# Two transformer layers on one core: norm weights folded into the modulation, x formed by GpSimd, and a skewed order of the token tiles at the stage boundaries

## The chip, the core and the metric

The kernel runs on one core of a Trainium2 chip. A core has five engines with their own instruction streams: TensorE (PE, matrix products; PEld in the profile is its loading of weights), VectorE (DVE), ScalarE (ACT), GpSimd (POOL) and SyncE (SP), which here only issues DMAs. They share an SBUF of 128 partitions; TensorE writes into PSUM, in eight banks of 128 x 512 fp32. An engine carries out its instructions in program order, and waits on semaphores that others raise. The metric is the device time of one execution in microseconds (us), the median of several runs.

## The reference

Two layers over 256 tokens of width 1024, fp32 throughout. Layer 0: attention, then a dense gated feed-forward (width 2816). Layer 1: a gated linear recurrence, then a top-2-of-8 mixture of experts (width 3584 each). Each of the four sub-layers is modulated by columns that depend on a vector c, and closed by a layer norm (the first line is layer_norm's; y is what the sub-layer makes of u):

```python
    return ((xf - mu) * lax.rsqrt(var + LN_EPS) * g.astype(jnp.float32) + b.astype(jnp.float32)).astype(x.dtype)
...
    mods = jnp.einsum('bd,ldm->lbm', jax.nn.silu(c), ada_w) + ada_b[:, None, :]
    for i in range(DEPTH):
        shift_m, scale_m, gate_m, shift_f, scale_f, gate_f = jnp.split(mods[i][:, None, :], 6, axis=-1)
...
        u = x * (1.0 + scale_m) + shift_m
...
        x = layer_norm(ALPHA * x + (1.0 + gate_m) * y, ln_g[i, 0], ln_b[i, 0])
        u = x * (1.0 + scale_f) + shift_f
...
        x = layer_norm(ALPHA * x + (1.0 + gate_f) * y, ln_g[i, 1], ln_b[i, 1])
```

## The kernel before

**Tiles.** The 256 tokens are two tiles t of 128, tokens on the partitions: x_t and y_t are 128 x 2 x 1024. For a product the left operand must have the feature on the partitions, so TensorE turns x_t by transposes of 128 x 128, four to a bank (turn_x, L899, transposes at L885). ScalarE empties each such bank into big_a with a scale and a shift for each partition, the modulation columns modc (split_left, L550, L555), and rounds big_a into l_hi (L561); VectorE makes the rest l_lo = big_a - l_hi (left_low, L1341).

**Products in three passes.** A weight part of 128 x 2048 (1 MB) comes by DMA from SyncE's queue into one of six slots raw. ScalarE rounds it into one of four buffers w_hi (L530; L522 in the experts), VectorE makes w_lo = raw - w_hi (low_part, L1287). A product of one token tile with 512 columns takes two parts: 8 slices of k, each w_hi by l_hi, w_lo by l_hi, w_hi by l_lo (L837 to L839), 24 matmuls in all. A part's buffer is freed by the matmuls of tile 1.

**ada units.** The modulation columns are silu(c) times ada_w, 24 units of 512 columns (12 a layer) of two parts each. They make no wide product: VectorE accumulates eight slices with ccol as scalar into y_t (ada_part, L1301 and L1307), TensorE adds over the partitions with four small matmuls (add_partitions, L888, L895), and VectorE reads the columns out with the bias (ada_read, L1317). They are strewn into the stream of parts by hand (plan_stream, L80): SyncE loads in that order, and VectorE carries out the ada parts which stand ahead of a weight part right before it makes this part's w_lo (before_experts, L1320). Units 10 to 21 stand in the feed-forward, two a group, and 22 and 23 in the recurrence's products. A call `splits.ahead(unit, more)` says how far ScalarE or VectorE works ahead at this point: up to `more` parts beyond the unit named.

**The stages.** Everything is written out by hand, one program an engine. In the order of TensorE: the products q, k, v; eight attention heads; the output products "wo" of attention (four, in the banks Y_B); norm 0; the dense feed-forward in six groups of 512 columns (the last of 256), each gate, up, the turn of h, down; norm 1; the eight products "rec" of the recurrence for both tiles, of which the first four (q and forget gate) are turned (turn_stage, L1057, and VectorE's copies L1553); the recurrence's small matmuls; its output products "rwo"; norm 2; the router; the experts; norm 3 and the output.

**A stage boundary.** norm (L1357), for both tiles one after the other on VectorE, once all four banks of a tile are there: two multiplies by the gate row (L1374), the residual with ALPHA x_t (L1382), statistics (L1386, L1388, L1390), (y - mean) g_row (L1392); ScalarE takes the square root (deviation, L590); VectorE the reciprocal (L1398) and x_t = y / deviation + b_row (L1400). Here x_t is at once the input of the next sub-layer and what the next norm's residual reads. TensorE turns tile 0, then tile 1, and begins with the first product of the next stage (turn_x_and_start, L908). g_row and b_row are loaded by broadcast DMAs from ScalarE's queue (load_ln_rows, L586). At norm 1 TensorE has done the last down of both tiles before it turns anything.

GpSimd makes constants at the start (L474 to L495) and one iota, and is idle else.

## Time and profile before

| what | value |
|---|---|
| median of 3 runs | 1670.72 us (1670.25 to 1672.18) |
| span of the profiled execution | 1671.7 us |
| VectorE busy | 1321.5 us (79%) |
| ScalarE busy | 1006.8 us (60%) |
| GpSimd busy | 3.6 us |
| w_lo on VectorE, 128 x 2048 (L1287) | 403 of 2.29 us |
| w_hi on ScalarE, 128 x 2048 (L522) | 336 of 1.92 us |
| ada slice on VectorE (L1307) | 168 of 0.75 us |
| moved by DMA | 482.67 MB, 289 GB/s on average |

The page of the profile describes one execution of its own, whose span is 1671.7 us. All moments below are microseconds of this span. "Waits" and "idle before" name who released an engine; the share of busy time is an average over stages with different limits.

### The profile page before, as it was taken

The numbers are of one execution on the slowest core, as the hardware profiler recorded it, in microseconds if no ns is written. First come the engines' busy times: TensorE is split into PE (matmuls) and PEld (weight loads), VectorE is DVE, ScalarE is ACT, GpSimd is POOL, SyncE is SP. The second block draws the span as 40 slices with busy tenths as digits, with TensorE's granted clock in tenths as the row PEclk, the third lists the DMA queues.
The fourth block names the chain that finished last, engine by engine and source line by source line (L and its number), as shares of the span: only waits on it lengthen the run. The fifth ranks groups of instructions, "written<-read, shape, count | busy, mean of one in ns | idle before, by whom it ended". The sixth has DMA issues, their size and how long they took to land.

```text
span 1671.7 us, 19291 instructions
## 1 busy us (share of the span) xinstructions
PE 1528.4 (91%) x7077; PEld 1251.2 (75%) x7077; DVE 1321.5 (79%) x1202; ACT 1006.8 (60%) x917; POOL 3.6 (0%) x33
## 2 busy tenths in 40 slices
PE   2896799998798778999999999999999999999994
PEld 2685678887676667887887887887887887887882
DVE  6875778776866677888888888888888888888885
ACT  1544434343447337776777776777776776776771
POOL 0000000000000000000000000000000000000000
PEclk9997899999799779999999999999999999999997
DMA  9881487876555135999999999999999999999980
GB/s 353 302 322 56 149 299 280 303 265 239 175 199 188 45 125 206 358 362 346 350 359 325 360 368 331 355 360 323 362 356 334 363 356 343 350 362 336 357 302 27
DMA packets 211964, 482.67 MB, mean 289 GB/s; under 512 B 8812, under 2 KB 10892, under 8 KB 211876
## 3 DMA queue, kind: packets, MB, share of 16 engines
q1 hardware_dynamic: 209124, 476.15, 79.1%
q10 hardware_dynamic: 2752, 5.28, 0.9%
q8 instruction: 64, 1.05, 0.3%
q14 instruction: 24, 0.20, 0.0%
HBM read 480.35 MB, written 1.05 MB: 288 GB/s over the span
## 4 chain that ended last, share of the span: by engine, by line
PE 79%; DVE 12%; ACT 5%; issue 2%; DMA 1%; SPq 0%; DVEq 0%; ACTq 0%
PE bank L837 24%; PE bank L839 23%; PE bank L838 23%; DVE w_lo L1287 3%; DVE y_t L1307 3%; PE bank L885 2%; PE bank L1157 2%; ACT w_hi L530 1%; PE bank L1171 1%; ACT big_a L555 1%; ACT w_hi L522 1%; DMA raw<-in_ada_w 1%; DVE x_t L1400 0%; PE bank L1136 0%; PE bank L1010 0%
## 5 line engine op out<-in xcount | busy, mean ns | idle before, releaser
L1287 DVE TENSOR_TENSOR w_lo<-raw,w_hi 128x2048 fp32r<-128x2048 f32 (+1 forms) x407 | 919.2, 2279 | 140.0 <-ACT w_hi L522 109.8
L522 ACT ACTIVATE w_hi<-raw 128x2048 fp32r<-128x2048 f32 x336 | 641.9, 1917 | 185.1 <-PE bank L839 183.6
L837 PE MATMUL bank<-w_hi,l_hi 128*128 128x512 f32 (+1 forms) x1376 | 547.7, 398 | 20.4 <-DVE w_lo L1287 9.4
L839 PE MATMUL bank<-w_hi,l_lo 128*128 128x512 f32 (+1 forms) x1376 | 536.8, 390 | 0.0
L838 PE MATMUL bank<-w_lo,l_hi 128*128 128x512 f32 (+1 forms) x1376 | 536.6, 390 | 0.0
L837 PEld LDWEIGHTS bank<-w_hi,l_hi 128*128 128x128 f32 x1376 | 262.0, 190 | 74.8 <-issue 18.7
L839 PEld LDWEIGHTS bank<-w_hi,l_lo 128*128 128x128 f32 x1376 | 261.3, 190 | 54.8
L838 PEld LDWEIGHTS bank<-w_lo,l_hi 128*128 128x128 f32 x1376 | 262.0, 190 | 50.6 <-issue 0.2
L837 PE MATMUL bank<-w_hi,hf_hi 128*128 128x512 f32 x536 | 212.2, 396 | 0.0
L839 PE MATMUL bank<-w_hi,hf_lo 128*128 128x512 f32 x536 | 208.6, 389 | 0.0
L838 PE MATMUL bank<-w_lo,hf_hi 128*128 128x512 f32 x536 | 208.6, 389 | 0.0
L530 ACT ACTIVATE w_hi<-raw 128x2048 fp32r<-128x2048 f32 (+1 forms) x71 | 130.9, 1863 | 54.1 <-PE bank L839 48.2
L1307 DVE SCALAR_TENSOR_TENSOR y_t<-raw,ccol,y_t 128x512 f32<-128x512 f32 x168 | 126.3, 752 | 5.5
L838 PEld LDWEIGHTS bank<-w_lo,hf_hi 128*128 128x128 f32 x536 | 100.7, 188 | 22.7 <-issue 2.2
L837 PEld LDWEIGHTS bank<-w_hi,hf_hi 128*128 128x128 f32 x536 | 100.6, 188 | 22.7 <-issue 1.9
L839 PEld LDWEIGHTS bank<-w_hi,hf_lo 128*128 128x128 f32 x536 | 100.6, 188 | 21.0
L662 ACT ACTIVATE hf_hi<-bank 128x512 fp32r<-128x512 f32 (+1 forms) x68 | 39.9, 587 | 78.2 <-PE bank L1010 65.7
L1524 DVE TENSOR_TENSOR hf_lo<-bank,hf_hi 128x512 fp32r<-128x512 f32 (+1 forms) x68 | 46.1, 678 | 26.3 <-ACT hf_hi L662 26.3
L580 ACT ACTIVATE tok<-bank 128x512 f32<-128x512 f32 x36 | 21.1, 595 | 68.9 <-PE bank L839 61.1
L885 PE MATMUL bank<-ident,tok 128*128 128x128 f32 x320 | 50.9, 288 | 12.7 <-DVE tok L1620 7.9
L885 PEld LDWEIGHTS bank<-ident,tok 128*128 128x128 f32 x320 | 41.5, 148 | 23.0 <-DVE tok L1620 8.5
L761 ACT ACTIVATE big_a<-bank,modc 128x128 f32<-128x128 f32 x72 | 27.1, 457 | 49.9 <-PE bank L1157 49.9
(210 smaller groups left out, 786.9 us busy)
## 6 DMA issues: line engine op xcount, KB each, us to landing
raw<-in_moe_w_gate SPq DMA_DIRECT2D x112, 1024.0 KB, 7.3
raw<-in_moe_w_up SPq DMA_DIRECT2D x112, 1024.0 KB, 7.3
raw<-in_moe_w_down SPq DMA_DIRECT2D x112, 1024.0 KB, 6.4
raw<-in_ada_w SPq DMA_DIRECT2D x48, 1024.0 KB, 6.3
raw<-in_rec_w_in SPq DMA_DIRECT2D x16, 1024.0 KB, 6.3
raw<-in_attn_w_in SPq DMA_DIRECT2D x12, 1024.0 KB, 5.9
raw<-in_ffn_w_down SPq DMA_DIRECT2D x11, 1024.0 KB, 4.8
raw<-in_ffn_w_gate SPq DMA_DIRECT2D x10, 1024.0 KB, 5.2
```

Of the source, the lines that this page charges most:

```text
L522: act.activation(w_hi[:, m % SPLITS, :], raw[:, raw_i % SLOTS, :], ACT.Copy).then_inc(hi_ready, 1)
L530: act.activation(w_hi[:, m % SPLITS, 0:n], raw[:, i % SLOTS, 0:n], ACT.Copy).then_inc(hi_ready, 1)
L662: act.activation(hf_hi[:, 0:width // P, :].rearrange("p k s -> p (k s)"), TURN_B[:, 0:width], ACT.Copy).then_inc(ready, 1)
L761: ins = act.activation(temp_flat[:, k * P:(k + 1) * P], SMALL_B[:, j * P:(j + 1) * P], ACT.Identity, scale=modc[:, 1, 4 * KD + k:4 * KD + ...
L837: pe.matmul(dst, hi, w_hi_k, start=start, stop=False)
L838: pe.matmul(dst, hi, w_lo_k, start=False, stop=False)
L839: return pe.matmul(dst, lo, w_hi_k, start=False, stop=stop)
L885: ins = pe.transpose(dst[:, j * P:(j + 1) * P], ins_of(j), ident[:])
L1157: ins = pe.matmul(SMALL_B[:, j * P:(j + 1) * P], x_t[:, t, k * P:(k + 1) * P], pick[:, bass.ds(e * SEQ + t * P, P)], start=(t == 0), stop= ...
L1287: dve.tensor_tensor(w_lo[:, m % SPLITS, 0:n], raw[:, raw_i % SLOTS, 0:n], w_hi[:, m % SPLITS, 0:n].bitcast(F32), ALU.subtract).then_inc(ra ...
L1307: ins = dve.scalar_tensor_tensor(out=dst, in0=w[:, k, :], scalar=ccol[:, kk:kk + 1], in1=dst, op0=ALU.mult, op1=ALU.add)
L1524: dve.tensor_tensor(hf_lo[:, 0:width // P, :].rearrange("p k s -> p (k s)"), TURN_B[:, 0:width], hf_hi[:, 0:width // P, :].rearrange("p k ...
```

## The change

**Fold.** x is no longer needed whole for the next sub-layer. The columns of ln_g and ln_b are loaded too (two small DMAs from SyncE's queue, one more transpose and copy), and fold(stage, layer, vec) makes from them modf: scale = g (1 + scale), shift = b (1 + scale) + shift, three small VectorE instructions, once for each of the three inner norms. The norm's last steps on VectorE become one, normalized(): x_t = (y - mean) / deviation in one tensor_scalar, without g_row and b_row. ScalarE modulates with modf (modulate_folded).

**The whole x on GpSimd.** x_t g_row + b_row, which the next residual needs, is made by GpSimd in place, after TensorE has turned the tile (whole_x): two passes of 128 x 1024 a tile, six tiles in all, twelve passes. The third time it goes to another place (x_last). GpSimd also takes over VectorE's four memsets ahead of the experts. g_row and b_row get memory of their own, and their DMAs from ScalarE's queue are issued later.

**Skew.** norm() is cut into gated, residual, variance, normalized, which are called for each tile apart, with w_lo in between. "wo" and "rwo" compute both columns of tile 0 first, then those of tile 1, and TensorE turns tile 0 of the normalized x between the halves of the last product (half_product). In the first group of the feed-forward tile 1 is turned in the middle of up of tile 0. In the last group the order is up(0), gate(1), gate row, down(0), up(1), turns, down(1); tile 0 is turned ahead of down(1). The recurrence takes its first four products in the order (0,0), (1,0), (0,1), (1,1), with tile 1 turned after the first.
**ada units.** The first feed-forward group has unit 10 alone, the last 19 alone; so four units, 20 to 23, stand in the recurrence, ahead of its units 2, 3, 4 and 5, where there were two, 22 and 23.

```diff
-ADA_IN_REC = 10 + 2 * len(FGROUPS)
...
+ADA_IN_FFN = [[10], [11, 12], [13, 14], [15, 16], [17, 18], [19]]
+ADA_IN_REC = 20
...
+REC_ITEMS = [(0, 0), (1, 0), (0, 1), (1, 1)] + [(u, t) for u in range(2, 8) for t in range(NT)]
...
     for g in range(len(FGROUPS)):
-        s += [("gate", g), ("ada", 10 + 2 * g), ("up", g), ("ada", 11 + 2 * g), ("down", g)]
-    s += [("rec", 0), ("ada", ADA_IN_REC), ("rec", 1), ("ada", ADA_IN_REC + 1)] + [("rec", n) for n in range(2, 8)]
-    return s + [("rwo", 0), ("rwo", 1)]
+        ada = [("ada", a) for a in ADA_IN_FFN[g]]
+        if g == 0:
+            s += [("gate", g), ("up", g)] + ada + [("down", g)]
+        else:
+            s += [("gate", g), ada[0], ("up", g)] + ada[1:] + [("down", g)]
+    s += [("rec", 0), ("rec", 1)]
+    for n in range(4):
+        s += [("ada", ADA_IN_REC + n), ("rec", n + 2)]
+    return s + [("rec", 6), ("rec", 7), ("rwo", 0), ("rwo", 1)]
...
+            def whole_x(stage, turned):
+                pool.wait_ge(ln_rows, 32 * (stage + 1))
+                for t in range(NT):
+                    pool.wait_ge(pair_full, turned[t])
+                    step(pool.tensor_tensor(x_t[:, t, :], x_t[:, t, :], g_row, ALU.mult))
+                    settled()
+                    pool.tensor_tensor(x_t[:, t, :], x_t[:, t, :], b_row, ALU.add).then_inc(x_whole, 1)
+            whole_x(0, (PAIR_AT["mod1"] + 2, PAIR_AT["mod1"] + 4))
+            whole_x(1, (PAIR_AT["mod2a"] + 2, PAIR_AT["mod2b"] + 2))
...
+            step(pool.memset(y_t[:], 0.0))
+            settled()
+            pool.memset(ye, 0.0).then_inc(zeros_ready, 1)
...
+                step(pool.tensor_tensor(x_last[:, t, :], x_t[:, t, :], g_row, ALU.mult))
+                settled()
+                pool.tensor_tensor(x_last[:, t, :], x_last[:, t, :], b_row, ALU.add).then_inc(x_whole, 1)
...
+            def modulate_folded(stage, t, split=True):
+                act.wait_ge(mod_folded, stage + 1)
+                for half in range(2):
+                    split_left(t, half, lambda k: dict(func=ACT.Identity, scale=modf[:, stage, 0, k:k + 1],
+                                                       bias=modf[:, stage, 1, k:k + 1]), split)
...
-            splits.ahead(("wo", 1))
-            modulate(0, 3, stage=0)
...
-            act.wait_ge(x_ready, NT)
-            load_ln_rows(0, 1)
+            splits.ahead(("wo", 1), 0)
+            sqrt_table()
+            splits.ahead(("wo", 1), 1)
+            deviation(0, 0)
+            splits.ahead(("wo", 1), 2)
+            modulate_folded(0, 0)
...
+            def half_product(dst, unit, t, h, n=W):
+                if unit in LEFTS:
+                    pe.wait_ge(l_lo_ready, 4 * LEFTS.index(unit) + 2 * t + h + 1)
+                if t == 0:
+                    pe.wait_ge(raw_used, RAW_AT[unit, h] + 1)
+                ins = wide_part(dst, l_hi, l_lo, t, SPLIT_AT[unit, h], h, n)
+                if t == NT - 1 and h == 0:
+                    ins.then_inc(firsts_used, 1)
...
             for u in range(2):
-                for t in range(NT):
-                    product(Y_B[2 * t + u], ("wo", u), t).then_inc(y_full, 1)
-            turn_x_and_start(1, ("gate", 0)).then_inc(gate_full, 1)
-            pe.wait_ge(pair_free, PAIR_AT["gate_row1"])
+                product(Y_B[u], ("wo", u), 0).then_inc(y_full, 1)
+            product(Y_B[2], ("wo", 0), 1).then_inc(y_full, 1)
+            half_product(Y_B[3], ("wo", 1), 1, 0)
+            turn_x(1, [0])
+            half_product(Y_B[3], ("wo", 1), 1, 1).then_inc(y_full, 1)
...
+            gate(0, 0)
+            half_product(UP_B, ("up", 0), 0, 0)
+            pe.wait_ge(ada_cols_read, 10)
+            turn_x(1, [1])
+            half_product(UP_B, ("up", 0), 0, 1).then_inc(up_full, 1)
...
+            gate(last_g, 0)
+            down(last_g - 1, 1)
+            add_partitions(ADA_IN_FFN[last_g][0])
+            up(last_g, 0)
+            gate(last_g, 1)
+            turn_h(last_g, 0)
             pe.wait_ge(silu_ready, steps)
             gate_row_product(1)
-            down(len(FGROUPS) - 1, 1)
-            turn_x_and_start(2, ("rec", 0)).then_inc(pair_full, 1)
-            pair[0] += 1
+            down(last_g, 0)
+            pe.wait_ge(pair_free, PAIR_AT["gate_row1"] + 2)
+            up(last_g, 1)
+            turn_h(last_g, 1)
+            turn_x(2, [0])
+            down(last_g, 1)
...
+            for i, (u, t) in enumerate(REC_ITEMS):
+                product(claim(), ("rec", u), t).then_inc(pair_full, 1)
+                if i == 0:
+                    turn_x(2, [1])
+                if 1 <= i <= 4 * NT:
+                    turn_stage(i - 1)
+                if i in (3, 5, 7, 9):
+                    add_partitions(ADA_IN_REC + (i - 3) // 2)
...
+            def fold(stage, layer, vec):
+                dve.wait_ge(ada_cols_read, layer * ADA_UNITS + 2 * vec + 4)
+                sources = modc[:, layer, (vec + 1) * KD:(vec + 2) * KD], modc[:, layer, vec * KD:(vec + 1) * KD]
+                step(dve.tensor_tensor(modf[:, stage, 0, :], lnc[:, 0, stage, :], sources[0], ALU.mult))
+                step(dve.tensor_tensor(modf[:, stage, 1, :], lnc[:, 1, stage, :], sources[0], ALU.mult))
+                settled()
+                dve.tensor_tensor(modf[:, stage, 1, :], modf[:, stage, 1, :], sources[1], ALU.add).then_inc(mod_folded, 1)
...
+            def normalized(stage, t):
+                st = stat[:, t, :]
+                dve.wait_ge(std_ready, NT * stage + t + 1)
+                step(dve.reciprocal(st[:, 15:16], st[:, 14:15]))
+                settled()
+                dve.tensor_scalar(x_t[:, t, :], y_t[:, t, :], st[:, 12:13], st[:, 15:16], ALU.subtract, ALU.mult)\
+                   .then_inc(z_ready, 1)
...
+            splits.ahead(("wo", 1), 0)
+            gated(0, 0)
+            residual(0, 0)
+            variance(0)
+            splits.ahead(("wo", 1), 1)
+            normalized(0, 0)
             splits.ahead(("wo", 1), 2)
-            norm(0)
-            left_lows(4, [1])
+            gated(0, 1)
+            left_lows(4, [0])
+            residual(0, 1)
+            variance(1)
+            splits.ahead(("wo", 1), 3)
+            normalized(0, 1)
+            splits.ahead(("wo", 1), 4)
...
             ada_read(ADA_IN_REC - 1)
-            norm(1)
-            splits.ahead(("down", len(FGROUPS) - 1), 2)
+            gated(1, 0)
+            residual(1, 0)
+            make_h(last_g, 1)
+            variance(0)
+            turned_low(NT * last_g + 2, width, hf_hi_ready, hf_ready)
+            normalized(1, 0)
+            splits.ahead(("down", last_g), 2)
+            left_lows(8, [0])
+            gated(1, 1)
+            residual(1, 1)
+            variance(1)
+            splits.ahead(("rec", 1), 0)
...
             for i in range(4 * NT):
-                u, t = i // NT, i % NT
-                splits.ahead(("rec", u), 2)
+                u, t = REC_ITEMS[i]
+                if i < 4:
+                    splits.ahead(("rec", 1), max(0, i - 1))
+                else:
+                    splits.ahead(("rec", u), 2)
                 dve.wait_ge(recturn_full, i + 1)
                 dst = (big_a if u < 2 else buf_b)[:, u % 2 * 4:u % 2 * 4 + 4, t * P:(t + 1) * P]
                 dve.tensor_copy(dst, TURN_B[:].rearrange("p (k s) -> p k s", k=4)).then_inc(recturn_read, 1)
-                if i == 2 * NT:
-                    ada_read(DEPTH * ADA_UNITS - 1)
...
+            ada_read(DEPTH * ADA_UNITS - 1)
+            fold(2, 1, 3)
...
+            make_diag(2)
             left_lows(12)
-            dve.wait_ge(o_gated, NT)
-            make_diag(2)
...
-            dve.wait_ge(x_ready, 3 * NT)
-            step(dve.memset(y_t[:], 0.0))
-            step(dve.memset(pick[:, NE * SEQ:(NE + 1) * SEQ], 0.0))
-            step(dve.memset(put_all[:, 0:SEQ], 0.0))
-            dve.memset(ye, 0.0).then_inc(zeros_ready, 1)
+            normalized(2, 1)
             splits.ahead(("rwo", 1))
...
+    nc = bacc.Bacc("TRN2", target_bir_lowering=False, num_devices=1, dynamic_dma_scratch_size=1024)
```

VectorE's order, attention to feed-forward, before (L1374 to L1400 are norm, the l_lo are those of the modulated x, L1301 and L1307 are an ada unit):

```order
L1374 TENSOR_TENSOR y_t<-bank,tok 128x512 x2
L1382 SCALAR_TENSOR_TENSOR y_t<-x_t,y_t 128x1024
L1386 BN_STATS stat<-y_t 128x6 x2
L1388 BN_AGGR stat<-stat 128x2
L1390 TENSOR_SCALAR stat<-stat 128x1
L1392 SCALAR_TENSOR_TENSOR y_t<-y_t,stat,tok 128x1024
L1341 TENSOR_TENSOR l_lo<-big_a,l_hi 128x4x128 x2
L1398 RECIPROCAL stat<-stat 128x1
L1400 SCALAR_TENSOR_TENSOR x_t<-y_t,stat,tok 128x1024
L1341 TENSOR_TENSOR l_lo<-big_a,l_hi 128x4x128 x2
L1301 TENSOR_SCALAR y_t<-raw,ccol 128x512
L1307 SCALAR_TENSOR_TENSOR y_t<-raw,ccol,y_t 128x512 x7
```

After (L1454 gated, L1467 residual, L1474 to L1478 variance, L1483 and L1485 normalized, L1366 is w_lo):

```order
L1366 TENSOR_TENSOR w_lo<-raw,w_hi 128x2048
L1483 RECIPROCAL stat<-stat 128x1
L1485 TENSOR_SCALAR x_t<-y_t,stat 128x1024
L1366 TENSOR_TENSOR w_lo<-raw,w_hi 128x2048
L1454 TENSOR_TENSOR y_t<-bank,tok 128x512 x2
L1420 TENSOR_TENSOR l_lo<-big_a,l_hi 128x4x128 x2
L1467 SCALAR_TENSOR_TENSOR y_t<-x_t,y_t 128x1024
L1474 BN_STATS stat<-y_t 128x6 x2
L1476 BN_AGGR stat<-stat 128x2
L1478 TENSOR_SCALAR stat<-stat 128x1
L1366 TENSOR_TENSOR w_lo<-raw,w_hi 128x2048
L1483 RECIPROCAL stat<-stat 128x1
```

Each tile's normalizing step now has one w_lo ahead of it, tile 1's multiply stands ahead of the l_lo of tile 0, and the ada unit is gone from this place.

VectorE's order in the recurrence's products, before (L1553 copies what TensorE has turned, L1301 to L1317 are an ada unit, `arena` is the forget gate's copy):

```order
L1553 COPY big_a<-bank 128x4x128 x2
L1301 TENSOR_SCALAR y_t<-raw,ccol 128x512
L1307 SCALAR_TENSOR_TENSOR y_t<-raw,ccol,y_t 128x512 x3
L1317 TENSOR_TENSOR modc<-bank,bias_c 128x4
L1307 SCALAR_TENSOR_TENSOR y_t<-raw,ccol,y_t 128x512 x4
L1287 TENSOR_TENSOR w_lo<-raw,w_hi 128x2048 x2
L1553 COPY big_a<-bank 128x4x128 x2
L1287 TENSOR_TENSOR w_lo<-raw,w_hi 128x2048 x2
```

After (L1689 the copy, L1380 to L1396 an ada unit):

```order
L1689 COPY big_a<-bank 128x4x128
L1380 TENSOR_SCALAR y_t<-raw,ccol 128x512
L1386 SCALAR_TENSOR_TENSOR y_t<-raw,ccol,y_t 128x512 x3
L1396 TENSOR_TENSOR modc<-bank,bias_c 128x4
L1386 SCALAR_TENSOR_TENSOR y_t<-raw,ccol,y_t 128x512 x4
L1366 TENSOR_TENSOR w_lo<-raw,w_hi 128x2048 x2
L1689 COPY arena<-bank 128x4x128 x2
L1380 TENSOR_SCALAR y_t<-raw,ccol 128x512
L1386 SCALAR_TENSOR_TENSOR y_t<-raw,ccol,y_t 128x512 x3
L1396 TENSOR_TENSOR modc<-bank,bias_c 128x4
L1386 SCALAR_TENSOR_TENSOR y_t<-raw,ccol,y_t 128x512 x4
```

An ada unit stands between a copy and a w_lo once in the upper piece and twice in the lower, the second time after the first copy pair of the forget gate.

TensorE's order at the end of "wo", before (L885 turns x_t, of both tiles):

```order
L837 MATMUL bank<-w_hi,l_hi 128x512
L838 MATMUL bank<-w_lo,l_hi 128x512
L839 MATMUL bank<-w_hi,l_lo 128x512
L885 MATMUL bank<-ident,x_t 128x128 x16
L837 MATMUL bank<-w_hi,l_hi 128x512
L838 MATMUL bank<-w_lo,l_hi 128x512
L839 MATMUL bank<-w_hi,l_lo 128x512
```

After (L949 turns x_t of tile 0, L898 to L900 are the three passes):

```order
L898 MATMUL bank<-w_hi,l_hi 128x512
L899 MATMUL bank<-w_lo,l_hi 128x512
L900 MATMUL bank<-w_hi,l_lo 128x512
L949 MATMUL bank<-ident,x_t 128x128 x8
L898 MATMUL bank<-w_hi,l_hi 128x512
L899 MATMUL bank<-w_lo,l_hi 128x512
L900 MATMUL bank<-w_hi,l_lo 128x512
```

The turn of tile 0 has moved ahead of the last twelve matmuls of "wo", and tile 1's is elsewhere.

## Rows read from the trace of the kernel before

**Rows 1.** The page: busy time of each engine, share of the span, instructions.

```profile
PE 1528.4 (91%) x7077; PEld 1251.2 (75%) x7077; DVE 1321.5 (79%) x1202; ACT 1006.8 (60%) x917; POOL 3.6 (0%) x33
```

**Rows 2.** Stretches: length, busy us (instructions) by engine, PEclk, DMA share, GB/s.

```profile
383.67:444.47 60.80, 46.03 (x235) 39.35 (x233) 47.07 (x63) 26.47 (x39) 0.00 (x0) 0.80 0.56 196
...
637.89:1640.00 1002.11, 995.22 (x4554) 814.61 (x4555) 849.77 (x501) 735.09 (x545) 0.00 (x0) 1.00 0.94 343
```

**Rows 3.** Waits of TensorE: line waited for: us in total, times, longest.

```profile
PE bank L885 <- DVE x_t L1400: 21.0, 4, 7.0
```

**Rows 4.** Timeline, TensorE, attention to feed-forward: start, us, engine, line, operation.

```profile
167.59 0.50 PE L837 MATMUL bank<-w_hi,l_hi 128*128 128x512 f32 x1 [0.93 <-DVE l_lo L1506]
...
189.25 0.39 PE L839 MATMUL bank<-w_hi,l_lo 128*128 128x512 f32 x1
...
200.14 0.45 PE L885 MATMUL bank<-ident,x_t 128*128 128x128 f32 x1 [6.97 <-DVE x_t L1400]
...
202.31 0.63 PE L838 MATMUL bank<-w_lo,l_hi 128*128 128x512 f32 x1
202.74 0.59 PE L839 MATMUL bank<-w_hi,l_lo 128*128 128x512 f32 x1
...
239.54 0.48 PE L837 MATMUL bank<-w_hi,l_hi 128*128 128x512 f32 x1
```

**Rows 5.** Timeline, TensorE, between the layers.

```profile
383.67 0.36 PE L837 MATMUL bank<-w_hi,l_hi 128*128 128x256 f32 x1
...
429.65 0.45 PE L885 MATMUL bank<-ident,x_t 128*128 128x128 f32 x1 [6.15 <-DVE x_t L1400]
...
444.47 0.27 PE L885 MATMUL bank<-ident,tok 128*128 128x128 f32 x1
```

**Rows 6.** Timeline, TensorE, recurrence.

```profile
451.29 0.27 PE L885 MATMUL bank<-ident,tok 128*128 128x128 f32 x1
...
460.87 0.47 PE L837 MATMUL bank<-w_hi,l_hi 128*128 128x512 f32 x1 [1.18 <-DVE w_lo L1287]
...
484.53 0.48 PE L837 MATMUL bank<-w_hi,l_hi 128*128 128x512 f32 x1
...
497.87 0.50 PE L837 MATMUL bank<-w_hi,l_hi 128*128 128x512 f32 x1 [1.69 <-ACT tok L580]
```

**Rows 7.** Timeline at the start: SyncE's queue, then VectorE.

```profile
2.03 0.30 SPq L426 DMA_DIRECT2D tok<-in_ada_b  x1
...
43.97 0.69 DVE L1341 TENSOR_TENSOR l_lo<-big_a,l_hi 128x512 fp32r<-128x512 f32 x1 [1.36 <-ACT l_hi L561]
45.77 2.29 DVE L1287 TENSOR_TENSOR w_lo<-raw,w_hi 128x2048 fp32r<-128x2048 f32 x1 [1.11 <-ACT w_hi L530]
```

**Rows 8.** Timeline, VectorE, tile 0 of the first norm.

```profile
184.34 0.69 DVE L1374 TENSOR_TENSOR y_t<-bank,tok 128x512 f32<-128x512 f32 x1 [1.23 <-PE bank L839]
...
188.56 0.15 DVE L1390 TENSOR_SCALAR stat<-stat 128x1 f32<-128x1 f32 x1
```

**Rows 9.** Timeline, VectorE, recurrence: around an ada unit, and the gate's arithmetic.

```profile
451.93 0.69 DVE L1553 COPY big_a<-bank 128x512 f32<-128x512 f32 x1 [5.22 <-PE bank L885]
...
458.44 2.29 DVE L1287 TENSOR_TENSOR w_lo<-raw,w_hi 128x2048 fp32r<-128x2048 f32 x1
...
494.16 1.23 DVE L1562 TENSOR_SCALAR arena<-arena 128x2048 f32<-128x2048 f32 x1
```

**Rows 10.** Timeline, ScalarE, the modulation of half a tile.

```profile
192.72 1.51 ACT L555 ACTIVATE big_a<-bank,modc 128x128 f32<-128x128 f32 x4 [2.27 <-PE bank L885]
```

**Rows 11.** Timeline, VectorE and TensorE, around the router.

```profile
609.41 0.28 DVE L1353 TENSOR_SCALAR tok<-ident,modc 128x128 f32<-128x128 f32 x1
...
609.77 0.45 PE L885 MATMUL bank<-ident,x_t 128*128 128x128 f32 x1
```

**Rows 12.** Timeline, GpSimd at the start; then VectorE's group L1382 by form.

```profile
3.11 0.41 POOL L488 TENSOR_SCALAR_AFFINE_SELECT tok<-ones 128x256 f32<-128x256 f32 x1
...
L1382 DVE SCALAR_TENSOR_TENSOR y_t<-x_t,y_t 128x1024 f32<-128x1024 f32 x8 | 9.8, 1225 | 0.7
```

330 lines of the change are left out of this document (196 added, 134 removed).

## The prediction, made before the changed kernel was run

> **What bounds the kernel now.** I read the page first: TensorE is busy 91% of the span, more than any other engine [rows 1]. The expert phase, 637.89 to 1640, has TensorE busy 995.2 of 1002.1 us at full clock [rows 2]: no norm lies there, and the change leaves its work alone. So what can be won lies before 618 us, in the places where TensorE waits. The view of the waits names them: transposes of x_t wait for the norm's last VectorE step, L1400, 21.0 us in four places and 7.0 at the longest [rows 3]. Whatever ends one of these holes earlier moves the whole rest forward, since TensorE bounds what follows.
>
> In place, between attention and feed-forward, the output products run from 167.59 to 189.64, tile 1 is turned at 200.14, and the second feed-forward group starts at 239.54 [rows 4]. Between the layers the last group starts at 383.67, tile 1 of x is turned at 429.65, and two products of the recurrence are done at 444.47 [rows 5]. TensorE is idle 14.8 of these 60.8 us, and its granted clock is 0.80 on average [rows 2].
>
> **The unit of work.** One product (24 wide matmuls, one token tile, 512 columns) takes about 5.45 us: the four products and four transposes (0.35 to 0.5 each) between 460.87 and 484.53 take 23.7 us, 11.85 a unit of two tiles [rows 6]. At the lower clock a matmul follows the last by 0.43 us (202.31 to 202.74) [rows 4], instead of 5.45 / 24 = 0.23.
>
> **1. Start.** Two more small DMAs stand ahead of the weights on SP's queue, 0.3 us each and a gap as that of 2.03: +0.7 [rows 7]. ScalarE forms the first two w_hi while it idles, so VectorE starts the first w_lo right behind the last l_lo, at 44.7 instead of 45.77: -1.1. TensorE waits for that w_lo, and what follows hangs on TensorE [rows 7]. I count -0.5 net (bounds -1.2 and +0.7).
>
> **2. Attention to feed-forward.** Both columns of tile 0 are now done first, from 167.59 on, at 178.6. VectorE's chain from the first multiply to a ready variance is 4.4 us (184.34 to 188.71) [rows 8]: 183.1. Ahead of the normalizing step it makes one w_lo, whose source ScalarE can only form when the third product's first half has freed a buffer (181.35 + 1.92 + 2.29 = 185.6); the step itself is a tensor_scalar from and to SBUF, half of L1562's 1.23 [rows 9], 0.65: 186.5. TensorE reaches the transposes at 186.85: no wait. The last half product ends at 190.65. VectorE then has tile 1's multiply (1.3) queued ahead of the first l_lo: 192.0 + 0.7, so TensorE waits 2.1 us. The first gate product ends at 198.2, half an up product waits 0.5 for w_lo, tile 1 is turned inside it, and gate of tile 1 waits 1.45 for its l_lo (ScalarE needs 1.5 us a half to modulate it [rows 10] and 0.6 to round it, and the product h stands ahead of l_lo on VectorE). Up of tile 1 starts at 212.5, one column sum fewer stands in this group, and the second group starts at 224.2 instead of 239.54: -15.3 (bounds -11, if the clock falls once for 3 us or one more w_lo comes late, and -17.5, if TensorE never waits).
>
> **3. Layer 0 to layer 1.** From gate of the last group (383.67, before's clock time) I lay out the new order: gate_row at 399.2, down of tile 0 to 403.8, its variance at 408.9. ScalarE has w_hi of a recurrence weight ahead of the deviation (409.9), so the normalized tile is there at 411.05 and TensorE, done at 407.5, waits 3.6. Down of tile 1 ends at 414.9. Ahead of l_lo VectorE has two w_lo (2.2 each): 416.1, a wait of 1.25. The first recurrence product ends at 421.65. Tile 1: l_lo, multiply, residual, statistics to 421.1, then two w_lo are queued ahead of the normalizing step: 426.35, so TensorE waits 4.75. The next product claims a bank only when ScalarE has emptied one (428.7), and ends at 434.2, against 444.47: -10.3. The waits of 3.6 and 4.75 are of the kind behind which the clock was low at 202.31; I charge 2 us for it (0 to 4). Net -8.3 (bounds -3 and -13).
>
> **4. Two ada units move into the recurrence.** This is where I expect the gain to be given back. VectorE needs 5.9 us for an ada unit (452.54 to 458.44, between the copy of 451.93 and the next w_lo) [rows 9]. Before, one unit stood between a copy and a w_lo there, and from its transpose at 451.29 to the product that needs the w_lo, 460.87, it was 9.6 us [rows 6], where TensorE had 6.8 of work. Now units 2, 3, 4 and 5 each have one. Unit 2 costs what it cost, less 1.0, as one column sum fewer stands behind. Units 3 and 4: from product to product but one 5.45 + 9.6 = 15.05 instead of 11.85: +3.2 each. Unit 5 stands behind the copy and the gate's arithmetic: the chain that ended at 497.87 [rows 6] becomes 5.9 longer, +5.9. The next wait, for the gate's logarithms, hangs on the same chain and moves with it. Sum +11.3, and 1.0 for a low clock behind a hole of 7 us (0 to 3). If VectorE worked ahead it would be 0; the order shows it doesn't. Bounds +4 and +15.
>
> **5. Router.** Tile 0 of the output product is normalized under tile 1's product. Tile 1's chain starts 0.4 later than before (601.3, the transposes lie ahead of it), takes 4.4 to the variance, then 1.65 for a diagonal, 0.85 for the step: 608.15 against the transposes at 609.77 [rows 11]. -1.6 (0 to -3). The diagonals for this norm's gate row move ahead of the l_lo; in return the first product waits for one l_lo where it waited for two, and I take these as cancelling. VectorE's four memsets go to GpSimd; nothing waited for them.
>
> **6. GpSimd's twelve passes over 128x1024.** Who waits for them: the residual of the next norm (far off) and a DMA. What they may hold up is VectorE. The trace has no such pass. GpSimd's own one-input row has 0.41 us for 256 columns, 1.6 for 1024; an upper bound is twice VectorE's two-input pass of 1.23, 2.5 us [rows 12]. If a VectorE instruction with two SBUF inputs waits for a running pass (nothing in the trace shows it), the passes push l_lo or w_lo: at 2.5 us 2.9 in part 2, 5.0 in part 3, 5.0 in the router's small instructions (passes from 611.4 to 621.4), 12.9 in all. Lower bound 0, without any hold. I take passes of 1.7, a little over the one-input row, which is the nearest: 0.1 + 2 x 1.7 + 1.8 (the last pass ends at 618.2, the router's instructions begin at 616.4) = 5.3.
>
> The Trainium skill speaks against this part: page "SBUF — State Buffer", section "Who interferes with whom", has a VectorE instruction with two SBUF inputs contend with a GpSimd instruction that reads SBUF, through a pair of ports held for a whole instruction. And "GPSIMD Engine Reference", section 3.1, times a two-input pass of 2048 fp32 at 4497 ns; an estimate by it is 2.25 us here, and the sum would be 6 us worse. No row here shows either.
>
> **Sum.** -0.5 - 15.3 - 8.3 + 12.3 - 1.6 + 5.3 = -8.1. The span of the profiled execution, 1671.7, is 1.0 above the median of 1670.72, inside the runs' own 1.9; against the median the forecast is 1662.6.
>
> **Rivals.**
> *A. The passes are long and hold VectorE* (2.5 us each): 12.9 instead of 5.3, 1670.2, no change. For it: nearly all of VectorE's work is w_lo with two SBUF inputs. Against: it needs the passes to win each time. The skill's rule above is this case; by its estimate 1669. 18%.
> *B. The recurrence stays free*: VectorE's program hides the ada units, 12.3 is not lost: 1650.3. Against it stands that 5.9 + 4.4 + 1.3 of VectorE work per unit already fill 11.6 of 11.9 us, and that the copies tie both engines. 10%.
> *C. Slower: the clock falls in the recurrence.* Each of four units has a hole of about 2.8 us. Should two of the four run at the lower clock, each takes 2 x 10.2 + 1.2 instead of 15.05, +7: 1676. It decides from 11.5 us of loss on, two units. Against: the hole of 1.18 us before 460.87 left the clock up, as the 0.47 of that matmul shows, against 0.63 at 202.31 [rows 4, 6]. 7%.
> *D. It doesn't do what it says*: the normalized tile 0 comes after TensorE ran dry at both boundaries, and half of 25.6 us stays: 1675. Against: 0.35 us of reserve at the first. 5%.
>
> **How the numbers follow.** Forecast 1662.6 at 55%; A 18, B 10, C 7, D 5; 5 lie between. 0.2% (3.3 us) is about what a measurement of this kernel can tell from no change: under 1667.4 is faster. That takes the forecast but for 0.03, B, and most of the rest: 0.68. Within: A and a part of the forecast's edge, 0.21. Slower: C, D, 0.11. The range 1652 to 1672 reaches from near B to past A and leaves out some 2 in 10; parts 2 to 4 alone give +-6.
>
> **What would show it.** In the changed profile: the second group's first gate product 15 us earlier; transposes of x_t behind waits of 0, 3.6 and 4.8 us; in the recurrence four products that wait for w_lo and column sums that wait for y_t, together 15 us, up from 5; GpSimd passes and their length, and w_lo over 2.29 us beside them. I am wrong if the recurrence from 444.47 to 511.44 (67 us) takes under 72 or over 84, or if w_lo beside a pass stretches.

## The result and the profile after

The changed kernel takes 1681.84 us (median of 7 runs, 1677.04 to 1683.93) against 1670.72 (7 runs): 1.0065 times the kernel before, 95% interval 1.005 to 1.008. Beside later experiments it came to 1.0062 (1.0039 to 1.0085). So the change makes the kernel 0.65% slower, 11 us, where 8 us less than before were forecast.

The page of the changed kernel, part 1 (answers to [rows 1]):

```profile
PE 1537.1 (91%) x7078; PEld 1256.0 (75%) x7078; DVE 1321.8 (79%) x1202; ACT 1007.1 (60%) x920; POOL 38.7 (2%) x49
```

GpSimd is now busy 38.7 us, TensorE 8.7 more than before. TensorE's waits (answers to [rows 3]; L949 are the transposes, L959 the column sums, L898 products, L1221 the router's count):

```profile
PE bank L959 <- DVE y_t L1386: 21.5, 7, 5.4
PE bank L949 <- DVE x_t L1485: 15.0, 3, 6.5
PE bank L898 <- DVE w_lo L1366: 10.6, 5, 6.7
...
PE bank L898 <- DVE l_lo L1420: 6.5, 2, 3.6
...
PE bank L1221 <- DVE arena L1798: 4.5, 1, 4.5
```

The transposes wait 15.0 us instead of 21.0. But 6.5 for l_lo and 4.5 in the router are new, and column sums wait 21.5 instead of 17.9.

To see where, I cut the span at seven moments of TensorE that exist in both kernels: the first product of "wo"; the turn of h that closes feed-forward group 0; the one that closes group 4; the turn behind the recurrence's fourth product; the first product of unit 6; the first of "rwo"; the first of the experts. They bound six stretches. In the changed profile, view of the stretches (columns as in [rows 2]):

```profile
168.56:230.69 62.13, 55.66 (x245) 45.22 (x246) 47.06 (x44) 29.35 (x37) 10.26 (x4) 0.95 0.57 194
230.69:374.89 144.20, 142.27 (x674) 118.70 (x673) 109.90 (x123) 53.42 (x40) 0.00 (x0) 1.00 0.82 286
374.89:447.07 72.18, 58.43 (x286) 47.92 (x285) 46.57 (x53) 31.02 (x44) 12.30 (x4) 0.88 0.44 152
447.07:518.30 71.23, 58.44 (x249) 47.36 (x248) 53.33 (x64) 27.91 (x24) 0.34 (x1) 0.88 0.71 249
518.30:582.55 64.25, 50.99 (x320) 41.27 (x321) 39.42 (x65) 34.33 (x64) 0.00 (x0) 0.85 0.33 115
582.55:648.28 65.73, 48.45 (x212) 38.67 (x211) 40.04 (x97) 27.77 (x55) 12.57 (x8) 0.79 0.20 66
```

The fourth stretch, the recurrence, in the kernel before:

```profile
457.22:511.44 54.22, 48.15 (x225) 39.19 (x224) 36.41 (x38) 27.24 (x24) 0.34 (x1) 1.00 0.56 192
```

Lengths in us, from the same rows of each kernel's profile. "Recurrence" is units 2 to 5; "intra" is units 6 and 7 and the recurrence's small matmuls; "router" is all from "rwo" to the experts. All experiments are told below:

| kernel | to group 0 | groups 1-4 | between layers | recurrence | intra | router | sum |
|---|---|---|---|---|---|---|---|
| before | 71.6 | 144.1 | 73.9 | 54.2 | 64.4 | 62.1 | 470.3 |
| changed | 62.1 | 144.2 | 72.2 | 71.2 | 64.3 | 65.7 | 479.7 |
| changed, second profile | 65.4 | 144.2 | 71.1 | 70.0 | 64.2 | 65.8 | 480.7 |
| no passes | 58.2 | 144.2 | 67.3 | 70.0 | 64.1 | 60.7 | 464.5 |
| late passes | 58.2 | 148.4 | 66.6 | 70.0 | 64.1 | 60.7 | 467.9 |
| one-input passes | 60.6 | 144.2 | 68.0 | 70.1 | 64.2 | 63.2 | 470.3 |
| two ada units back | 63.4 | 145.2 | 76.9 | 59.2 | 67.1 | 64.9 | 476.7 |
| ada units early | 61.4 | 144.2 | 70.7 | 53.6 | 63.7 | 65.5 | 459.0 |
| before, with four ada units | 65.8 | 144.2 | 66.3 | 70.0 | 64.9 | 62.4 | 473.5 |
| same, ada units early | 65.6 | 144.2 | 66.3 | 53.6 | 66.2 | 61.7 | 457.6 |
| filled holes | 65.6 | 144.2 | 71.8 | 66.8 | 68.4 | 65.0 | 481.9 |
| filled in recurrence alone | 61.9 | 144.2 | 70.3 | 66.8 | 65.5 | 64.9 | 473.6 |
| e_best | 59.7 | 144.2 | 67.1 | 53.6 | 63.8 | 60.3 | 448.6 |
| e_best2 | 58.2 | 144.2 | 61.3 | 53.6 | 63.5 | 60.1 | 440.9 |

Two profiles of the same kernel differ by up to 3.3 us in the first column and 1.3 in the others. What lies ahead of "wo" is left out: it took from 160.4 to 168.8 us in these profiles, by the attention heads, which ran at one or the other level of the clock in kernels with the same heads (a head's transposes took 0.90 us for three, or 0.55; the granted clock of this part was 0.93 to 1.00). The experts and the output behind them are left out too: 1033.8 us before and in the changed kernel, but from 1031.1 to 1039.0 in all these profiles, and I can't explain that spread. The medians are over such draws, and the sum column is the better scale for a part.

So the changed kernel wins 9.5 (and 6.2 in its second profile) to group 0 and 1.7 to 2.8 between the layers, loses 17.0 (15.8) in the recurrence and 3.7 in the router.

In place: TensorE at the first gate product, at the turn of tile 1 between the layers, and in the recurrence (answers to [rows 4 to 6]):

```profile
195.21 0.79 PE L898 MATMUL bank<-w_hi,l_hi 128*128 128x512 f32 x1 [3.60 <-DVE l_lo L1420]
...
424.02 0.48 PE L949 MATMUL bank<-ident,x_t 128*128 128x128 f32 x1 [6.49 <-DVE x_t L1485]
...
426.79 0.80 PE L898 MATMUL bank<-w_hi,l_hi 128*128 128x512 f32 x1 [0.80 <-ACT big_a L585]
...
448.60 0.24 PE L959 MATMUL bank<-ones,y_t 128*128 128x1 f32 x1 [0.94 <-DVE y_t L1386]
...
450.80 0.77 PE L898 MATMUL bank<-w_hi,l_hi 128*128 128x512 f32 x1 [1.18 <-DVE w_lo L1366]
...
483.87 0.51 PE L898 MATMUL bank<-w_hi,l_hi 128*128 128x512 f32 x1 [1.18 <-DVE w_lo L1366]
...
504.59 0.77 PE L898 MATMUL bank<-w_hi,l_hi 128*128 128x512 f32 x1 [0.36 <-DVE w_lo L1366]
```

VectorE at the end of the boundary and in the recurrence (answers to [rows 9]; L1689 is the copy, L1380 begins an ada unit):

```profile
441.79 0.69 DVE L1689 COPY big_a<-bank 128x512 f32<-128x512 f32 x1 [5.22 <-PE bank L949]
...
442.40 0.47 DVE L1380 TENSOR_SCALAR y_t<-raw,ccol 128x512 f32<-128x512 f32 x1
...
448.37 2.28 DVE L1366 TENSOR_TENSOR w_lo<-raw,w_hi 128x2048 fp32r<-128x2048 f32 x1
...
491.67 0.69 DVE L1689 COPY arena<-bank 128x512 f32<-128x512 f32 x1 [5.14 <-PE bank L949]
...
496.25 0.48 DVE L1380 TENSOR_SCALAR y_t<-raw,ccol 128x512 f32<-128x512 f32 x1
```

GpSimd's passes and memset, timeline of the changed kernel:

```profile
406.59 4.48 POOL L509 TENSOR_TENSOR x_t<-x_t,ln_row 128x1024 f32<-128x1024 f32 x1 [194.48 <-PE bank L949]
...
411.14 2.74 POOL L511 TENSOR_TENSOR x_t<-x_t,ln_row 128x1024 f32<-128x1024 f32 x1
...
616.68 1.82 POOL L522 MEMSET y_t<- 128x2048 f32 x1
...
621.90 2.35 POOL L530 TENSOR_TENSOR tok<-tok,ln_row 128x1024 f32<-128x1024 f32 x1
...
624.20 2.34 POOL L528 TENSOR_TENSOR tok<-x_t,ln_row 128x1024 f32<-128x1024 f32 x1
...
626.62 2.34 POOL L530 TENSOR_TENSOR tok<-tok,ln_row 128x1024 f32<-128x1024 f32 x1
```

VectorE's instructions beside them:

```profile
191.72 0.69 DVE L1454 TENSOR_TENSOR y_t<-bank,tok 128x512 f32<-128x512 f32 x1 [1.81 <-PE bank L900]
...
408.74 2.88 DVE L1420 TENSOR_TENSOR l_lo<-big_a,l_hi 128x512 fp32r<-128x512 f32 x1
...
616.03 2.28 DVE L1366 TENSOR_TENSOR w_lo<-raw,w_hi 128x2048 fp32r<-128x2048 f32 x1
...
624.45 0.16 DVE L1780 FIND_INDEX8 ridx<-arena 128x8 uint32<-128x8 f32 x1
...
624.53 2.03 DVE L1781 TENSOR_TENSOR arena<-arena 128x1 f32<-128x1 f32 x1
...
626.67 2.32 DVE L1785 TENSOR_SCALAR arena<-carry,arena 128x8 f32<-128x8 bf16 x1
```

This is what the prediction had as an assumption. The l_lo of 408.74 takes 2.88 us, where one took 0.69 [rows 7]: it ends when the pass of 406.59 has ended (411.07) and half a microsecond of its own has gone. That pass took 4.48, and not 2.35, as it waited itself for the w_lo that ended at 408.81; the next, issued at 411.14, waits for the l_lo and takes 2.74. In the router a 128x1 tensor_tensor takes 2.03, until the pass of 624.20 ends, and a tensor_scalar of 128x8 takes 2.32, the length of the pass of 626.62. The memset of 616.68 holds nothing: the w_lo beside it takes its 2.28. Nor are the two multiplies from PSUM at 191.72 (1.29 for both, beside passes to 192.17 and from 192.25 on) and the find_index at 624.45 held. A pass lasts 2.35 us when alone.

### The profile page after: what moved, and what is told of

Same layout as the page of the kernel before. It is cut to its first block, busy times and chain, and to the rows that moved or that the text cites. A ratio compares the mean times of both kernels' runs of the same rounds, so it can differ in the third digit from the quotient of the medians.

```text
span 1682.1 us, 19326 instructions
## 1 busy us (share of the span) xinstructions
PE 1537.1 (91%) x7078; PEld 1256.0 (75%) x7078; DVE 1321.8 (79%) x1202; ACT 1007.1 (60%) x920; POOL 38.7 (2%) x49
## 4 chain that ended last, share of the span: by engine, by line
PE 65%; DVE 7%; ACT 3%; issue 1%; DVEq 0%; ACTq 0%
PE bank L898 19%; PE bank L900 19%; PE bank L899 19%; PE bank L1235 2%; PE bank L949 2%; DVE w_lo L1366 2%; PE bank L1249 1%; DVE y_t L1386 1%; ACT w_hi L552 1%; ACT w_hi L560 1%; PE bank L1163 0%; ACT big_a L585 0%; PE bank L1171 0%; ACT arena L768 0%; DVE y_t L1843 0%
## 5 line engine op out<-in xcount | busy, mean ns | idle before, releaser
L1366 DVE TENSOR_TENSOR w_lo<-raw,w_hi 128x2048 fp32r<-128x2048 f32 (+1 forms) x407 | 918.9, 2277 | 129.5 <-ACT w_hi L552 103.9
L898 PE MATMUL bank<-w_hi,l_hi 128*128 128x512 f32 (+1 forms) x1376 | 550.8, 400 | 25.0 <-DVE w_lo L1366 10.6
L900 PE MATMUL bank<-w_hi,l_lo 128*128 128x512 f32 (+1 forms) x1376 | 539.7, 392 | 0.0
L898 PEld LDWEIGHTS bank<-w_hi,l_hi 128*128 128x128 f32 x1376 | 263.3, 191 | 80.5 <-issue 21.2
L900 PEld LDWEIGHTS bank<-w_hi,l_lo 128*128 128x128 f32 x1376 | 262.6, 191 | 55.7
L898 PE MATMUL bank<-w_hi,hf_hi 128*128 128x512 f32 x536 | 212.8, 397 | 0.4 <-DVE hf_lo L1636 0.4
L900 PE MATMUL bank<-w_hi,hf_lo 128*128 128x512 f32 x536 | 209.1, 390 | 0.0
L898 PEld LDWEIGHTS bank<-w_hi,hf_hi 128*128 128x128 f32 x536 | 101.1, 189 | 23.8 <-issue 1.9
L900 PEld LDWEIGHTS bank<-w_hi,hf_lo 128*128 128x128 f32 x536 | 100.9, 188 | 21.2
L696 ACT ACTIVATE hf_hi<-bank 128x512 fp32r<-128x512 f32 (+1 forms) x68 | 39.9, 587 | 65.7 <-PE bank L1064 53.2
L949 PE MATMUL bank<-ident,tok 128*128 128x128 f32 x320 | 51.2, 290 | 12.4 <-DVE tok L1756 7.9
L604 ACT ACTIVATE tok<-bank 128x512 f32<-128x512 f32 x36 | 20.9, 594 | 65.8 <-PE bank L900 57.2
L949 PEld LDWEIGHTS bank<-ident,tok 128*128 128x128 f32 x320 | 41.9, 150 | 22.7 <-DVE tok L1756 8.5
L819 ACT ACTIVATE big_a<-bank,modf 128x128 f32<-128x128 f32 x72 | 27.1, 456 | 50.2 <-PE bank L1235 50.2
```

The source lines that it names most:

```text
L696: act.activation(hf_hi[:, 0:width // P, :].rearrange("p k s -> p (k s)"), TURN_B[:, 0:width], ACT.Copy).then_inc(ready, 1)
L819: ins = act.activation(temp_flat[:, k * P:(k + 1) * P], SMALL_B[:, j * P:(j + 1) * P], ACT.Identity, scale=modf[:, 2, 0, k:k + 1], bias=mo ...
L898: pe.matmul(dst, hi, w_hi_k, start=start, stop=False)
L900: return pe.matmul(dst, lo, w_hi_k, start=False, stop=stop)
L949: ins = pe.transpose(dst[:, j * P:(j + 1) * P], ins_of(j), ident[:])
L1366: dve.tensor_tensor(w_lo[:, m % SPLITS, 0:n], raw[:, raw_i % SLOTS, 0:n], w_hi[:, m % SPLITS, 0:n].bitcast(F32), ALU.subtract).then_inc(ra ...
```

## The experiments

**1. Without the passes.** One pass over 128x1 a tile is left of the two over 128x1024 (shown for the inner norms; x_last the same), so the residuals use an unscaled x.

```diff
-                    step(pool.tensor_tensor(x_t[:, t, :], x_t[:, t, :], g_row, ALU.mult))
-                    settled()
-                    pool.tensor_tensor(x_t[:, t, :], x_t[:, t, :], b_row, ALU.add).then_inc(x_whole, 1)
+                    pool.tensor_tensor(x_t[:, t, 0:1], x_t[:, t, 0:1], g_row[:, 0:1], ALU.mult).then_inc(x_whole, 1)
```

> The changed kernel without GpSimd's passes: each tile's two passes over 128x1024 are one over 128x1, so x for the next residual is left unscaled (part of the computation is left out). Theory one (passes and VectorE exclude each other): in the changed kernel four places on TensorE's path carry their weight, 1.5 us of the 3.60 wait for l_lo, 1.4 of the 2.87 wait, about 3.9 on the turn of tile 1 between the layers, 3.9 in the router (wait for L1798 of 4.45 against 0.55). Together 10.7 us: about 1671, the router's wait back near 0.6, the l_lo waits near 2.1 and 1.5. Theory two (the loss is all in the moved ada units): nothing changes, 1680 to 1683. The recurrence's stretch stays about 17 us longer than before's by both.

1666.93 us, 0.9971 of before (0.996 to 0.9983), 4 below theory one. The sum falls by 15.3: 4.0 to group 0, 4.8 between the layers, 5.1 in the router, and 1.2 in the recurrence, which is no more than two profiles differ by. TensorE's timeline there:

```profile
190.79 0.59 PE L894 MATMUL bank<-w_hi,l_hi 128*128 128x512 f32 x1 [2.05 <-DVE l_lo L1416]
...
413.63 0.47 PE L945 MATMUL bank<-ident,x_t 128*128 128x128 f32 x1 [4.33 <-DVE x_t L1481]
...
614.95 0.28 PE L1217 MATMUL bank<-arena,before 128*128 128x8 f32 x1 [0.54 <-DVE arena L1794]
```

2.05 instead of 3.60 for l_lo, 4.33 instead of 6.49 for tile 1, 0.54 instead of 4.45 in the router. The passes cost 15 us, half as much again as theory one had added up. Without them, the rest of the change is 0.3% faster than the kernel before.

**2. Two ada units back in the feed-forward.** Not quite at their old places: unit 11 now stands behind down of the first group.

```diff
-ADA_IN_FFN = [[10], [11, 12], [13, 14], [15, 16], [17, 18], [19]]
-ADA_IN_REC = 20
+ADA_IN_FFN = [[10, 11], [12, 13], [14, 15], [16, 17], [18, 19], [20, 21]]
+ADA_IN_REC = 22
...
+            add_partitions(ADA_IN_REC - 1)
             down(last_g, 0)
```

> The changed kernel with two ada units in the recurrence, as in the kernel before, instead of four; units 11 and 21 go back to the feed-forward, behind down of the first group and ahead of down of the last. Theory one: units standing between a copy and a w_lo on VectorE make the recurrence 17 us longer than before (from the fourth product's end to the third unit from the end). With two the two late ones (ahead of units 4 and 5) cost nothing: 10 to 13 us less in the recurrence, of which 1 to 3 come back as a later down in the last feed-forward group: 1669 to 1673. Rival (it is the skewed order of the first four products, or the tile order, that makes the recurrence slow): the stretch stays within 3 us of the changed kernel's, 1679 or more.

1678.47, 1.0045 (1.0028 to 1.0062), 5 above the first theory's range and next to the rival's. The recurrence does fall to 59.2, by 12, so the rival's mechanism is not it. But 4.7 of it come back between the layers (unit 21 stands ahead of down), 1 in the groups, and 2.8 in the stretch behind, where no unit stands and other runs scatter as much. With the order on VectorE as it is, moving units mostly chooses where they are paid for.

**3. The ada units ahead of the copy.** The same instructions; on VectorE each unit of the recurrence stands ahead of the wait for the turn that it stood behind.

```diff
+                if i % 2:
+                    ada_early(ADA_IN_REC + i // 2)
                 dve.wait_ge(recturn_full, i + 1)
```

> The changed kernel, and in VectorE's program alone each ada unit of the recurrence stands ahead of the copy that it stood behind (made while VectorE waits for TensorE's turn). No instruction more or less. Theory one (the order on VectorE makes the holes, not the amount of work): the waits before the products of units 2 to 5 and the low clock behind them go, 12 to 16 us less: 1666 to 1670. Rival (VectorE is full in the recurrence: 11.6 of 11.9 us a unit): the waits move to other products, and under 5 us are won: 1677 or more.

1663.54, 0.9959 (0.9944 to 0.9975), 18 us less than the changed kernel and 2.5 below theory one's range. The recurrence takes 53.6, 0.6 less than in the kernel before, with twice its ada units. VectorE's timeline shows why:

```profile
425.45 0.69 DVE L1700 COPY big_a<-bank 128x512 f32<-128x512 f32 x1 [2.56 <-PE bank L949]
...
426.06 0.48 DVE L1380 TENSOR_SCALAR y_t<-raw,ccol 128x512 f32<-128x512 f32 x1
...
432.03 0.68 DVE L1700 COPY big_a<-bank 128x512 f32<-128x512 f32 x1
...
437.28 0.69 DVE L1700 COPY big_a<-bank 128x512 f32<-128x512 f32 x1 [2.37 <-PE bank L949]
```

The unit of 426.06 runs in the time that VectorE spent waiting in the changed kernel, the 5.22 us ahead of the copy of 441.79 above; the copy comes right behind it, and TensorE's waits for w_lo and for column sums between units 2 and 5 are gone. The same amount of work fits; it was its place in the queue.

**4. The passes elsewhere.** Stage 0 in feed-forward groups 1 and 2, stage 1 behind the last fold, stage 2 in the experts:

```diff
-            whole_x(0, (PAIR_AT["mod1"] + 2, PAIR_AT["mod1"] + 4))
-            whole_x(1, (PAIR_AT["mod2a"] + 2, PAIR_AT["mod2b"] + 2))
+            whole_x(0, ((silu_ready, NT + 1), (silu_ready, 2 * NT + 1)))
...
+            whole_x(1, ((mod_folded, 3), (mod_folded, 3)))
...
             for t in range(NT):
+                pool.wait_ge(moe_sems[0]["gate_full"], 2 + t)
```

> The changed kernel with GpSimd's passes put elsewhere: stage 0 in feed-forward groups 1 and 2, stage 1 behind the last fold (where VectorE waits 9.9 us for ScalarE), stage 2 inside the experts. All twelve are done. Theory one: as without passes, 1671, within 1 us of e_no_passes, since a w_lo pushed by 2.4 us is taken up by the parts made ahead. Rival (a pass costs wherever it stands, as the feed-forward and the experts have TensorE busy to 99%): 1676 to 1682.

1673.43, 1.0016 (1.0003 to 1.0029), 6.5 over the kernel without passes, not within 1. To group 0, between the layers and in the router the time is that without passes. A loss is new: groups 1 to 4 take 4.2 us more, where two passes together stood in one group. By the sum column the whole is 3.4 over the kernel without passes; the experts, where four passes stand now, took 1.6 more, which is inside that stretch's spread. Four slices of an ada unit in group 1, 3.1 us elsewhere, took 7.16 (timeline of VectorE; passes ran from 268.05 to 273.38):

```profile
267.56 7.16 DVE L1383 SCALAR_TENSOR_TENSOR y_t<-raw,ccol,y_t 128x512 f32<-128x512 f32 x4
```

**5. A pass with one input.** One of the four lines; the others are changed alike, and x is left unscaled.

```diff
-                    step(pool.tensor_tensor(x_t[:, t, :], x_t[:, t, :], g_row, ALU.mult))
+                    step(pool.tensor_scalar(x_t[:, t, :], x_t[:, t, :], 1.0, None, ALU.mult))
```

> The changed kernel with each GpSimd pass a tensor_scalar over the same 128x1024 (times 1.0, one SBUF input) instead of a tensor_tensor with two; x is left unscaled (part of the computation is changed). Theory one a (any GpSimd instruction that reads SBUF excludes VectorE's two-input ones): the passes are shorter, 1.6 us by four times the 0.41 us row, and VectorE's held instructions show up to 1.6 us more: 15 x 1.6 / 2.35 = 10 us of cost instead of 15, 1677. Theory one b (only GpSimd instructions with two inputs exclude): no VectorE instruction is held, 1667 as without passes.

1673.36, 1.0011 (0.9998 to 1.0024): between theory one a, 1677, and one b, 1667. A pass with one input is longer, 2.77 us, not shorter, and holds VectorE less. GpSimd's timeline, then VectorE's:

```profile
618.45 2.77 POOL L528 TENSOR_SCALAR tok<-x_t 128x1024 f32<-128x1024 f32 x1
```

```profile
618.54 0.97 DVE L1785 TENSOR_SCALAR arena<-carry,arena 128x8 f32<-128x8 bf16 x1
...
619.42 0.22 DVE L1786 TENSOR_SCALAR arena<-carry,arena 128x8 f32<-128x8 bf16 x1
...
619.56 0.14 DVE L1789 TENSOR_SCALAR arena<-arena 128x1 f32<-128x1 f32 x1
```

The tensor_scalar of 618.54 takes 0.97 instead of 2.32 (0.23 with no pass beside it), and its successors run while the pass goes on to 621.22. The whole costs 5.9 us (470.3 against 464.5) where the shorter two-input passes cost 15.3.

**6. The ada part alone, on the kernel before.**

```diff
-ADA_IN_REC = 10 + 2 * len(FGROUPS)
+ADA_IN_FFN = [[10], [11, 12], [13, 14], [15, 16], [17, 18], [19]]
+ADA_IN_REC = 20
```

> The kernel before with one part of the change alone: unit 10 alone in the first feed-forward group, 19 alone in the last, and four ada units in the recurrence, at the same places of the stream as in the changed kernel. No skew, no fold, no passes. Theory one: the stretch from the fourth recurrence product's end to unit 6 grows from 54.2 to about 71, the norm between the layers wins 2 to 4 from the missing unit: 1683 to 1687. Rival (the loss needs the new tile order of the first products): the stretch stays under 60, 1665 to 1672.

1677.31, 1.0044 (1.0031 to 1.0057), 6 below theory one's range, as the boundaries win more. The recurrence takes 70.0, so the loss there belongs to the units alone. Their absence at the boundaries wins 5.8 and 7.6. Against this row, the skew and the fold without passes win 7.6 to group 0 (a part of it perhaps by unit 10, which stands ahead of up here and behind it in the changed kernel) and 1.7 in the router; between the layers they win nothing (1.1 lost, inside two profiles' difference): there, all that the change won came from the unit taken away. No run parts the skew from the fold, or from the small changes beside them (the early w_hi, sqrt_table, the memsets, the DMA scratch).

**7. The same with early units:** the edit of 3 on this kernel, and for the first four copies VectorE makes w_lo only as far ahead as in the changed kernel (`splits.ahead`).

> The kernel before with only the ada part of the change (e_before4) and, on VectorE, each ada unit of the recurrence ahead of the copy instead of behind it. No skew, no fold, no GpSimd passes. Theory one: e_before4 keeps its gains from the units taken away at the boundaries (-5.9 and -7.6 in its trace), and the recurrence's +15.8 goes: the stretch from the fourth product's end to unit 6 takes 53 to 55 us, and the whole 1656 to 1660. So most of what e_best wins over the kernel before would need neither the skew nor the fold. Rival (the early order works only with the changed order of the first four products): the recurrence keeps 5 us or more, 1662 or later.

1659.41, 0.9925 (0.9911 to 0.9938), as expected. Some 70% of what the next kernel wins needs no skew, no fold and no GpSimd.

**8. Both corrections, e_best.** Experiment 3, and the passes as in 4, but stage 0 with one pass in each of groups 1 to 4:

```diff
+                    g = 1 + 2 * t + q
+                    pool.wait_ge(raw_used, RAW_AT[SPLIT[SPLIT_AT[("down", g), 1] + 2]] + 1)
+                    ins = pool.tensor_tensor(x_t[:, t, :], x_t[:, t, :], row, ALU.add if q else ALU.mult)
```

> The changed kernel with both corrections: ada units ahead of the copies on VectorE (e_early), and all twelve GpSimd passes where VectorE has room (stage 0: one pass in each of the feed-forward groups 1 to 4, behind a w_lo after which VectorE waits; stage 1 behind the last fold; stage 2 in the experts). By the stretches measured so far the parts add: -3.9 attention to feed-forward, -4.8 between the layers, -5.1 in the router, -17.7 in the recurrence, and 0 to +2 in the feed-forward groups: 1650 to 1653, some 20 us under the kernel before. If the two losses share a cause, only the larger is won: 1662.

1653.7, 0.9895 (0.988 to 0.9909), 0.7 above the range. The groups are back at 144.2: a single pass in each costs nothing there. Stretch by stretch the causes add: 31.5 us by the stretches won one by one, 31.1 measured in the sum column. The medians give less, 28 us where the two corrections won 15 and 18 alone; of the missing 5, 2.7 may lie in the experts (1036.6 us in this profile, 1033.8 in the changed kernel's), and the rest is open.

**9. Tile 1's step ahead of the w_lo, e_best2.**

```diff
-            splits.ahead(("rec", 1), 0)
             normalized(1, 1)
+            splits.ahead(("rec", 1), 0)
```

> e_best with one pair of VectorE's steps swapped between the layers: the normalizing step of tile 1 stands ahead of the two w_lo of the recurrence's unit 1 instead of behind them. In e_best TensorE waits 4.3 us for that tile and the two w_lo take 4.5. Theory one: the tile is turned 3.5 us earlier, the next product then waits up to 1 us for its w_lo: 2 to 3.5 us less, 1650 to 1652. Rival (ScalarE's modulation and the bank set the product's start anyway, the wait moves to the w_lo): within 1 us of e_best, 1653 to 1654.

1650.24, 0.986 (0.9841 to 0.988), 1.4% under the kernel before, the fastest measured; about half of that is experiment 7's. TensorE between the layers in e_best:

```profile
416.11 1.97 PE L957 MATMUL bank<-ident,x_t 128*128 128x128 f32 x8 [4.32 <-DVE x_t L1502]
```

and in e_best2:

```profile
412.01 0.33 PE L957 MATMUL bank<-ident,x_t 128*128 128x128 f32 x1 [0.29 <-DVE x_t L1502]
...
414.32 0.50 PE L906 MATMUL bank<-w_hi,l_hi 128*128 128x512 f32 x1 [0.80 <-ACT big_a L597]
```

TensorE waits 0.29 for tile 1 instead of 4.32 in e_best, and the product behind it goes at full clock throughout (5.6 us to its turn instead of 7.0 in e_best), which the expectation had not counted: 5.7 won between the layers.

**10. Holes filled.** Matmuls that nobody reads, in TensorE's holes:

```diff
+                    fill(22 if i == 9 else 3, Y_B[3])
                     add_partitions(ADA_IN_REC + (i - 3) // 2)
...
+                if i in (4, 6, 8):
+                    fill(5, Y_B[3])
                 product(claim(), ("rec", u), t).then_inc(pair_full, 1)
...
+                    fill(27, Y_B[0])
                     turn_x(2, [1])
```

> The changed kernel with matmuls that nobody reads (128x512, into a bank that is free) in TensorE's holes: 14 ahead of the turn of tile 0 between the layers, 27 ahead of that of tile 1, and in the recurrence 3 ahead of a column sum (22 ahead of the last) and 5 ahead of the product behind it. At full clock they take 0.23 us each and fill the holes, no more. Theory one (TensorE's low clock follows its own idle time): the products behind the holes that took 8.5 (units 0 and 2), 7.3 (unit 4) and 7.2 (unit 5) us take 5.5 each, and down 2.7 instead of 4.4: some 10 us less, 1672. Rival (the low clock comes from elsewhere): nothing, 1682, or more where the filling itself runs at the low clock.

1684.13, 1.0076 (1.0061 to 1.0091): not 10 us less. Yet the products behind the holes do go at full clock: the granted clock of the recurrence is 1.00 instead of 0.88, and it takes 66.8 instead of 71.2. The stretch behind it goes the other way:

```profile
444.04:510.88 66.84, 62.23 (x296) 49.94 (x294) 53.33 (x64) 27.90 (x24) 0.34 (x1) 1.00 0.76 266
510.88:579.31 68.43, 55.17 (x320) 44.67 (x321) 39.41 (x65) 34.32 (x64) 0.00 (x0) 0.79 0.31 108
```

Between the layers the filling won nothing (TensorE's timeline):

```profile
401.78 0.33 PE L949 MATMUL bank<-ident,x_t 128*128 128x128 f32 x1 [0.20 <-DVE x_t L1497]
...
411.19 0.77 PE L898 MATMUL bank<-w_hi,l_hi 128*128 128x512 f32 x1 [5.57 <-issue]
```

Tile 0 was turned earlier, its pass began earlier (403.02) and met VectorE's w_lo, whose two took 6.69 instead of 4.49, so the first product waited 5.57. And the stretch behind the recurrence took 68.4 instead of 64.3, at a granted clock of 0.79 instead of 0.85. The experts took 1039.0, 5.2 more than in the changed kernel, where nothing was changed. To tell the two fillings apart, the one in the recurrence alone:

> The changed kernel with the filling matmuls of e_filled in the recurrence alone (3 or 22 ahead of a column sum, 5 ahead of the product behind it), none between the layers. In e_filled the recurrence became 4.4 us shorter at full clock and the stretch behind it 4.2 longer at a lower one. Reading one (what the clock gives in the recurrence it takes back in the next stretch): recurrence near 67, the stretch behind near 68, the whole as the changed kernel, 1680 to 1683. Reading two (the longer stretch came from the filling between the layers, or by chance): recurrence near 67, the next near 64, 1677 to 1679.

1676.61, 1.0036 (1.0024 to 1.0048), beside the changed kernel again:

> The changed kernel itself, beside e_fill_rec on the same chip, as its level: 1.0065 of the kernel before by the first runs, 1680 to 1683.

1683.59. So the second reading fits better: 3 to 4 us in the recurrence are kept (66.8 at a granted clock of 1.00), and the next stretch takes 65.5. The whole is 7 us less; in the profiles 3.5 of it lie in the first column, about what two profiles of one kernel differ by there. What made the next stretch 68.4 in experiment 10 (the other filling, or chance) is not settled.

## Why the prediction was wrong

**1, the start: a small miss.** The first product comes 0.47 later (48.67 against 48.20), not 0.5 earlier; by "wo" it is 0.97 later. The two DMAs cost 0.94 where 0.7 was laid out (x is there at 13.82 instead of 12.88). And the second of the early w_hi (1.91 us from 35.48) stands in front of the modulation, which begins 1.7 later than before (37.29 against 35.61). It did shorten the wait for the first w_lo, 6.67 against 7.87.

**2, attention to feed-forward: mechanism right, size off.** -15.3 forecast, -9.5 and -6.2 measured, -13.4 without passes. The transposes of tile 0 run without a wait, as laid out. The wait for l_lo was 3.60, not 2.1 (2.05 without passes), and the matmuls behind it went at the low clock (0.79 for the first), which I had only as a bound.

**3, between the layers: the places right, -8.3 forecast, -1.7 measured, -6.6 without passes.** At the second product of the recurrence, where the forecast ended, it is -0.8. The waits were 3.41 (forecast 3.6) and then 6.49 (4.75; 4.33 without passes). Passes took 4.8 of the difference; they were a term of their own. What I had wrong here is where the gain comes from: by experiment 6 the removed unit alone wins 7.6 and the skew nothing more, with two w_lo ahead of tile 1's step. I had read these two and counted their 4.4 us, but not against the simpler edit; swapping them wins 5.7 (experiment 9).

**4, the ada units: waits right, the clock missing.** I forecast 11.3 in waits and 1.0 for the clock. From product to product the holes before units 2 to 6 are 3.73, 3.66, 3.66, 7.63 and 1.1 us (between the end of one product and the next one's start) against 3.65, 0.35, 0.35, 1.87 and 2.5 before: 11.1 more. The rest is the clock, sized at 1.0 and 6 in fact: the first product of unit 2 took 8.4 to its turn and that of unit 4 7.2 instead of 5.5, and the two of unit 5 took 12.6 instead of 11.1; that of unit 3 took its 5.5. With the holes filled the recurrence took 3 to 4 less. This is rival C's mechanism, which I gave 7% because one hole had left the clock up. I had read that hole as 1.18 us, the last wait ahead of 460.87, when from product to product it was 3.65. And C had priced two whole units at the low clock, 13 us: too much, as the clock was back within one product. From the second product to unit 6 it took 83.1 us, just inside the 72 to 84 that I had named.

**5, the router: right without the passes** (-1.4 against -1.6).

**6, the passes: the step that failed.** 5.3 forecast, 15.3 measured. The sum took the hold for granted and erred in its size. A pass takes 2.35 us, not 1.7: I had scaled a one-input row, and a one-input pass of this size takes 2.77 (experiment 5), so that row said nothing of length. My upper bound, passes of 2.5 us, was near (12.9), the places too: 4.0, 4.8, 5.1 against 2.9, 5.0, 5.0. The sign that I had named came: an l_lo of 0.69 us took 2.88 beside a pass.

The Trainium skill's page "SBUF — State Buffer", section "Who interferes with whom", has VectorE instructions with two SBUF inputs contend with GpSimd's reads, and an estimate by "GPSIMD Engine Reference", section 3.1 (half of its 4497 ns for 2048 columns), is 2.25 us. For two-input passes the trace agrees with both: 2.35 us, and VectorE held to the pass's end. For one-input passes it doesn't: in experiment 5 a hold ended long before the pass did. I set the case at 18%.

Rivals A and C both came, and together. From the forecast's -8.1 to the profiles' +10.4 (spans 1682.1 and 1671.7) it is 18.5 us: passes 10.0 (1.2 of it in the recurrence), recurrence 3.5 without them, start 1.5 up to "wo", the first boundary 1.9 and the second 1.7 without their passes, 0.2 in the router, less 0.3 in the stretch between. I had priced each rival as if the other stayed away, and the range's end of 1672 went little past A and left C out.

## What to carry to other kernels

A second engine that shares something with the critical one isn't free because it is idle: place its work where the engine that it holds up has slack, one piece at a time. When an engine serves a chain, put work that depends on nothing ahead of its waits and not behind them; here that alone turned +17 us into -0.6. And try the smallest part of an edit by itself: a unit taken away at the boundaries, with early units, gave 12 us and needed none of the rest.

## What the runs showed of the hardware

- GpSimd's two-input pass over 128x1024 fp32 (2.35 us) and VectorE's tensor_tensor from SBUF exclude each other for whole instructions, in both directions and at the sizes seen: a 128x1 one took 2.03, an l_lo of 0.69 took 2.88, and a pass that met a w_lo took 4.48. A one-input tensor_scalar (128x8, bf16 to fp32) was held too. VectorE's instructions from PSUM, max and find_index beside a pass were not, nor a w_lo beside GpSimd's memset.
- GpSimd's one-input pass is longer (2.77) and held VectorE's instructions for 0.3 to 0.9 us only (a tensor_scalar of 0.23 took 0.97, an l_lo of 0.69 took 1.02).
- Behind holes of 3.7 to 7.6 us between products TensorE went on at the lower of its two clock levels for a part or all of the next product in some places and not in others: 2.8 us more in the product of 450.80 (hole of 3.73), 1.6 in that of 483.87 (3.66), nothing in that of 468.75 (3.66 too). With the holes filled the granted clock of the recurrence stayed at 1.00.
